# First weight tiles of the second pass on GpSimd, every second low half on VectorE, and attention branch c in steps of two items

## The diff under test

The first four tiles of the second pass are no longer split by ScalarE and VectorE during the picks but by GpSimd after its last fetch. In the loop after them VectorE makes the second and the fourth low half of four, and GpSimd the first and third. In branch c TensorE goes two items a step: transposes of the item before last, both items' scores, a head's value product where one is due, transposes of the last item, and a whole gate chunk, where before it was half a chunk per item. At the last block of the picks TensorE does the due `fore_products` before turning back the block before.

```diff
 def fore_width(t):
-    k0, k1 = FORE_PARTS[t] if t < len(FORE_PARTS) else (0, KD)
-    return (k1 - k0) * P
+    return (FORE_PARTS[t][1] - FORE_PARTS[t][0]) * P
...
-    return [t for t in range(len(FORE_PARTS) + RING) if (TILE_END[t - RING] if t >= RING else W_ROWS_TO + 6 + 2 * t) + lag == n]
+    return [t for t in range(len(FORE_PARTS)) if (TILE_END[t - RING] if t >= RING else W_ROWS_TO + 6 + 2 * t) + lag == n]
...
-                    for n in range(0 if not fore else RING, RING):
+                    for n in range(RING):
                         split(a_.tile0 + n, l, KD, behind_fetch=n + 1 + (RING if up == "up2" else 0))
                     with gp.Fori(0, 10) as i:
                         for j in range(4):
-                            if fore and j == 3:
-
-                                gp.wait_ge(w_low, i + 1)
-                                gp.tensor_tensor(tick[:, 0:1], tick[:, 1:2], tick[:, 1:2], ALU.add).then_inc(w_split.sem, 1)
+                            if fore and j % 2 == 1:
+
+                                gp.wait_ge(w_low, i * 2 + j // 2 + 1)
+                                gp.tensor_tensor(tick[:, j - 1:j], tick[:, 1:2], tick[:, 1:2], ALU.add).then_inc(w_split.sem, 1)
                             else:
                                 rest(a_.tile0 + RING + j, hi + j, KD, i * 4)
...
+            fore_next = 0
             for q in range(WINDOWS):
                 tc, part = divmod(q, 4)
                 if part == 0 and tc > 0:
+                    if tc == NB - 1:
+                        while fore_next < fore_step(q * WINDOW + 2):
+                            fore_products(fore_next)
+                            fore_next += 1
                     turn_back(tc - 1)
...
-                for s in range(18):
-                    if s < 16 and s % 2 == 0:
-                        h, qb = item_c(s)
-                        if s > 1:
-
-                            pe.wait_ge(exp_ready.sem, exp_ready.at(48 + s, l))
+
+                def turn_c(i):
+
+                    pe.wait_ge(prob_ready.sem, prob_ready.at(48 + i + 1, l))
+                    turn_tile(work[:, i % 4, :], l)
+
+                def values_c(h, turns):
+
+                    wait_total(l)
+                    pe.wait_ge(turn_read.sem, turn_read.at(t_base + turns, l))
+                    for b in range(NB):
+                        mm = pe.matmul(total[:], vt[:, b, h * P:(h + 1) * P], pt_c[h % 2][:, b, :], start=b == 0, stop=b == NB - 1)
+                    mm.then_inc(summed.sem, 1)
+
+                for t in range(10):
+                    if 1 <= t <= 8:
+                        turn_c(2 * t - 2)
+                    if t < 8:
+                        h, qb = item_c(2 * t)
+                        if t > 0:
+
+                            pe.wait_ge(exp_ready.sem, exp_ready.at(48 + 2 * t, l))
                         for m in range(2):
                             pe.matmul(score[m][:], qk[:, h + m, qb * P:(qb + 1) * P], qk[:, 6 + h + m, :], start=True, stop=False)
                         for m in range(2):
                             r = 64 * m
                             pe.matmul(score[m][:], qk[r:r + 64, 4 + h // 2, qb * P:(qb + 1) * P], qk[r:r + 64, 10, :],
                                       start=False, stop=True).then_inc(scored.sem, 1)
-                    if s < 16:
-                        linear(AT_L["gate_c"], s // 2, l, normed, share=(s % 2, 2))
-                    if s >= 8 and s % 8 < 2:
-                        h = 2 * (s // 8 - 1) + s % 8
-                        wait_total(l)
-                        pe.wait_ge(turn_read.sem, turn_read.at(t_base + s - 1, l))
-                        for b in range(NB):
-                            mm = pe.matmul(total[:], vt[:, b, h * P:(h + 1) * P], pt_c[h % 2][:, b, :], start=b == 0, stop=b == NB - 1)
-                        mm.then_inc(summed.sem, 1)
-                    if 1 <= s <= 16:
-                        pe.wait_ge(prob_ready.sem, prob_ready.at(48 + s, l))
-                        turn_tile(work[:, (s - 1) % 4, :], l)
+                    if t in (4, 5, 8, 9):
+                        values_c(2 * (t // 4 - 1) + t % 4, 2 * t - 1 if t % 4 == 0 else 2 * t - 2)
+                    if 1 <= t <= 8:
+                        turn_c(2 * t - 1)
+                    if t < 8:
+                        linear(AT_L["gate_c"], t, l, normed)
...
-                        if low:
-                            weight_low(TILES_1 + at_.tile0 + RING + 3, KD, 4, i * 4)
+                            if low:
+                                weight_low(TILES_1 + at_.tile0 + RING + 2 * p + 1, KD, 2 * p + 2, i * 4)
```

More of the change, by code:

```diff
@@ L457, in build @@
         w_loaded = [sem(f"w_loaded{i}") for i in range(RAW_SLOTS)]
-        w_hi = sig("w_hi", len(FORE_PARTS) + RING, 2 * FFN_HI + HI_FIRST + sum(AT_L[s].tiles for s in HI_STAGES))
+        w_hi = sig("w_hi", len(FORE_PARTS), 2 * FFN_HI + HI_FIRST + sum(AT_L[s].tiles for s in HI_STAGES))
         w_split = sig("w_split", TILES_1, TILES_L)
@@ L529, in build @@
         p_gate = sem("p_gate")
-        high_written = sig("high_written", -RING, 2 * RING)
+        high_written = sig("high_written", 0, 2 * RING)
         query_high = sem("query_high")
@@ L896, in ffn @@
                             if n in LOW_ON_DVE:
-                                gp.wait_ge(w_low, 10 + LOW_ON_DVE.index(n) + 1)
+                                gp.wait_ge(w_low, 2 * 10 + LOW_ON_DVE.index(n) + 1)
                                 gp.tensor_tensor(tick[:, 3:4], tick[:, 1:2], tick[:, 1:2], ALU.add).then_inc(w_split.sem, 1)
@@ L1415, in _ @@
                         fore_sums()
-                    for s in range(fore_step(n), fore_step(n + 1)):
-                        fore_products(s)
+                    while fore_next < fore_step(n + 1):
+                        fore_products(fore_next)
+                        fore_next += 1
             turn_back(NB - 1)
```

## The program it belongs to

```python
for l in range(DEPTH_2):
    x = x + 0.5 * swiglu(rms_norm_2(x, ffn1_norm[l]), ffn1_w13[l], ffn1_w2[l])
    h = rms_norm_2(x, mix_norm[l])
    ...
    oc = mla(cq, ckv, ckr, c_q_norm[l], c_w_uq[l], c_kv_norm[l], c_w_ukv[l], cos, sin)
    ...
    gates = jax.nn.sigmoid(h @ w_gate[l] + b_gate[l]).reshape(b, s_len, N_BRANCH, D_MODEL)
    x = x + jnp.sum(gates * proj, axis=2) @ w_out[l]
    x = x + 0.5 * swiglu(rms_norm_2(x, ffn2_norm[l]), ffn2_w13[l], ffn2_w2[l])

def mla(...):
    def block(args):
        qn, qp = args
        sc = (jnp.einsum('bqhd,bkhd->bhqk', qn, k_nope) + jnp.einsum('bqhd,bkd->bhqk', qp, k_pe)).astype(jnp.float32) * scale
        p = jax.nn.softmax(sc, axis=-1).astype(v.dtype)
        return jnp.einsum('bhqk,bkhd->bqhd', p, v)
```

## The kernel as it stood

| | before |
|---|---|
| time, median of 3 | 4204.0 us (4202.61 to 4206.78) |
| profiled execution: time / span | 4203.93 us / 4202.1 us |
| PE busy | 3970.4 us (94%) |
| PEld busy | 2863.1 us (68%) |
| DVE busy | 2291.2 us (55%) |
| POOL busy | 2209.0 us (53%) |
| ACT busy | 1442.9 us (34%) |
| mean granted TensorE clock | 0.982 |

### Its profile

The page is one execution under the profiler, slowest core; times in us unless marked ns, Lnnn a source line. Parts: engine busy times, 40 slices in busy tenths (PEclk is TensorE's granted clock), DMA queues, the critical chain, the costliest instruction groups (busy, mean ns, idle before and its releaser), DMA issues.

```text
span 4202.1 us, 52029 instructions
## 1 busy us (share of the span) xinstructions
PE 3970.4 (94%) x17600; PEld 2863.1 (68%) x17600; DVE 2291.2 (55%) x4421; ACT 1442.9 (34%) x3096; POOL 2209.0 (53%) x2881
## 2 busy tenths in 40 slices
PE   9999988888789999989999999999999999999998
PEld 7877633333336666679867768888888867768887
DVE  8376887887866766555375434321331375434321
ACT  3142322222245444455243323322332143323322
POOL 7646633333333333348835637556665735637654
PEclk9999999899999999999999999999999999999999
DMA  5342799999999999955412313333333312313332
GB/s 149 88 112 71 316 427 427 427 427 427 421 426 421 415 419 423 425 214 178 128 40 71 91 49 102 99 93 99 95 98 94 99 41 71 96 46 105 95 95 75
DMA packets 190865, 839.69 MB, mean 200 GB/s; under 512 B 41744, under 2 KB 44480, under 8 KB 125120
## 3 DMA queue, kind: packets, MB, share of 16 engines
q0 software_dynamic: 73728, 536.90, 30.4%
q1 hardware_dynamic: 91904, 293.46, 22.2%
q10 hardware_dynamic: 25024, 6.69, 0.8%
HBM read 831.47 MB, written 4.59 MB: 199 GB/s over the span
## 4 chain that ended last, share of the span: by engine, by line
PE 70%; DMA 14%; DVE 9%; issue 2%; ACT 2%; POOL 1%; DVEq 1%; ACTq 0%; POOLq 0%; SPq 0%
PE bank L954 17%; PE bank L956 17%; PE bank L955 17%; PE bank L1353 7%; DMA rows_o<-in_peer_uv,of_picks_int 5%; DMA rows_x<-in_peer_uv,of_picks_int 4%; DVE rows_o L2802 1%; PE bank L1048 1%; DMA row_temps<-in_peer_uv,of_picks_int 1%; POOL wl L781 1%; DMA rows_w<-in_peer_uv,of_picks_int 1%; DMA work<-in_peer_uv,of_picks_int 1%; DVE rows_x L2802 1%; DVE rows_w L2802 1%; PE bank L1386 1%
## 5 line engine op out<-in xcount | busy, mean ns | idle before, releaser
L781 POOL TENSOR_TENSOR wl<-raw,wh 128x256 fp32r<-128x256 f32 (+1 forms) x1024 | 824.9, 835 | 246.4 <-ACT wh L2062 221.6
L954 PE MATMUL bank<-xh,wh 128*128 128x512 f32 (+1 forms) x2304 | 881.4, 383 | 3.3 <-POOL wl L781 3.3
L956 PE MATMUL bank<-xh,wl 128*128 128x512 f32 (+1 forms) x2304 | 862.9, 375 | 0.0
L955 PE MATMUL bank<-xl,wh 128*128 128x512 f32 (+1 forms) x2304 | 862.2, 374 | 0.0
L781 POOL TENSOR_TENSOR wl<-raw_more,wh 128x256 fp32r<-128x256 f32 (+1 forms) x812 | 628.0, 804 | 300.3 <-ACT wh L2062 289.7
L954 PEld LDWEIGHTS bank<-xh,wh 128*128 128x128 f32 x2304 | 434.4, 189 | 106.1 <-issue 28.3
L956 PEld LDWEIGHTS bank<-xh,wl 128*128 128x128 f32 x2304 | 434.2, 188 | 79.2
L955 PEld LDWEIGHTS bank<-xl,wh 128*128 128x128 f32 x2304 | 434.8, 189 | 74.3 <-issue 2.2
L1353 PE MATMUL bank<-rows_o,diag 128*128 128x512 f32 x676 | 326.9, 618 | 47.7 <-ACT diag L2018 46.8
L2860 DVE TENSOR_TENSOR work<-bank,rstd 128x512 f32<-128x512 f32 (+1 forms) x184 | 114.9, 627 | 458.0 <-PE bank L956 457.0
L2009 ACT ACTIVATE of_picks<-of_picks 128x1 f32<-128x1 f32 (+1 forms) x302 | 61.2, 203 | 744.4 <-DVE rows_o L2802 257.4
(11 more groups left out here) (585 smaller groups left out, 7991.5 us busy)
## 6 DMA issues: line engine op xcount, KB each, us to landing
raw_more<-in_w_l SPq DMA_DIRECT2D x186, 512.0 KB
raw<-in_w_l SPq DMA_DIRECT2D x182, 512.0 KB
raw<-in_w SPq DMA_DIRECT2D x54, 512.0 KB
raw_more<-in_w_l SPq DMA_DIRECT2D x40, 448.0 KB
raw<-in_w_l SPq DMA_DIRECT2D x40, 448.0 KB
raw_more<-in_w_l SPq DMA_DIRECT2D x28, 256.0 KB
raw<-in_w_l SPq DMA_DIRECT2D x28, 256.0 KB
raw<-in_w SPq DMA_DIRECT2D x20, 256.0 KB
```

The lines of the kernel that those rows point to most:

```text
L781: last = gp.tensor_tensor(wl[:, slot, c], source[:, c], f32(wh[:, slot, c]), ALU.subtract)
L954: pe.matmul(out, wh[:, slot, c], ah, start=k == 0, stop=False)
L955: pe.matmul(out, wh[:, slot, c], al, start=False, stop=False)
L956: mm = pe.matmul(out, wl[:, slot, c], ah, start=False, stop=k == last)
```

## Expected

TensorE was taken to bound the kernel wherever the change acts, except in the tail of the picks, so its waits are paid in full; 4204 + 23 - 1.5 - 3 = 4222.5 us, predicted 4221 us, 8 in 10 between 4209 and 4229.

## Timing with the edit

Run time went up by 0.64%.

The changed kernel takes 4229.09 us (median of 6 runs, 4226.2 to 4232.82), the kernel before 4203.31 us on the same chips: the ratio is 1.0064 with a 95% interval of 1.0053 to 1.0075, so it is slower by about 26 us. The ratio leaves out one slow run of the six of the kernel before (4946.45 us), which its median still counts. The profiled execution took 4226.98 us with a span of 4225.2 us and a mean granted clock of 0.981.

The account below looks back on a forecast made before the run.

Parts of the forecast that it names:

- Direction: Whole kernel: slower at 0.83, within 0.2% at 0.13, faster at 0.04.
- The wait in the plain steps: Branch c, steps 1, 2, 3, 6 and 7: about 1.7 us of idle TensorE each, awaiting VectorE's scaling.
- Step 5: Branch c: VectorE splits head 1 (1.4 us), then reduces and scales (1.5 us); TensorE waits about 3.1 us.
- Whole gate chunks: Branch c: two fewer changes between gate and transposes per step; 16 steps give back about 1.5 us.
- The branch c sum: Branch c: waits of 11.6 us per layer, twice 23 us, less 1.5 us given back by whole chunks.
- The first tiles on GpSimd: End of the picks: four splits on idle GpSimd end near 1825 us, before needed; worth 1 to 2 us.
- the second low half on VectorE: Loop after the picks: shortens its start, where TensorE waits 4.5 us in all; worth 1 to 2 us.

## Review

### Why the prediction was right in its cause and short in its size

In step t of the new order TensorE computes the scores of items 2t and 2t+1; steps 1, 2, 3, 6 and 7 are the plain ones, and a layer's stretch is its time from the first score matmul to the first matmul of the projection.

The main cause of the measured loss of 25.8 us (4203.3 to 4229.1 us) is that TensorE's new order in branch c asks for the transposes of item 2t-1 directly behind the scores of item 2t, while VectorE, left as it was, scales item 2t-1 only after it has waited for those scores and reduced them. The trace shows 22.4 us of new TensorE idle in twelve waits for that scaling, and twice 1.7 us that TensorE lost to a lower clock in the step with the longest of them. With TensorE's branch c changed alone the kernel took 4230.5 us, with everything but that change 4202.1 us, and with the changed kernel's VectorE scaling the item before the wait instead of after it 4205.5 us (the kernel before, run beside these three, took 4202.5 us).

- *Direction: right.* Slower was forecast, with a time of 4221 us and an upper bound of 4229; the time is 4229.1 us, just above that bound and 8 us above the forecast. The forecast's own sum was 4222.5 us; no term is given for the 1.5 us between the two.
- *The wait in the plain steps, forecast as 1.7 us in five steps a layer: right.* The trace has 1.64 us of idle five times a layer, and a step takes 10.99 us where without the wait, with VectorE's order mended, it takes 9.27: 1.72 us each.
- *Step 5, where VectorE must also split a head's value product before that scaling, forecast as 3.1 us: right as a wait, mis-sized as a cost, and this is the step that failed.* The wait is 3.01 us, but behind it TensorE's granted clock fell from 2.4 to 1.2 GHz for 3.4 us in both layers, which costs another 1.7 us. The step takes 17.56 us, and 12.75 us once VectorE scales first and splits the head one item later, so that no wait is left: it costs 4.8 us and not 3.1, for two layers 3.4 us more. The prediction counted idle time only. With the scaling moved and the head's split left where it was, the wait shrank to 2.2 us, the clock stayed at 2.4 GHz, and the step cost 15.15 - 12.75 = 2.4 us. The Trainium skill, page "TensorE: Matmul & The Clock Gate", section "Part 1: The HAM clock gate", says that an idle TensorE falls back to 1.2 GHz and that where the change comes is not tied to the kernel's start; the 0.58 granted behind the wait of 3.01 us agrees with the first, and that the same wait came with 3.4 us at the low level in one layer and 6.8 us in the other, in the kernel with TensorE's branch c changed alone, is in keeping with the second.
- *Whole gate chunks, forecast as 1.5 us back: nearly right.* With both of VectorE's calls moved and all these waits gone a layer's stretch is 90.07 us against 90.69 before, so 1.2 us for two layers.
- *The branch c sum.* 5 x 1.72 + 4.8 - 0.6 = 12.8 us a layer, which is 103.48 - 90.69; twice that is 25.6 us, where 21.5 were forecast.
- *The first tiles on GpSimd and the second low half on VectorE, forecast as 3 us back (1 to 2 us each): the second of the two is the other term that was wrong.* With branch c put back the kernel took 4202.1 us against 4202.5, a ratio of 0.9998 (0.9989 to 1.0008), which is too wide to tell 3 us from nothing; the traces tell more. Over the last 36 of the 2048 matmuls of the picks' sums the four profiled kernels with the new tiles take 21.7 us, and the two with the old ones (the kernel before, and the one with TensorE's branch c changed alone) 24.2: 2.5 us won at the end of the picks. But over the 180 matmuls that begin ten before the second pass's sum of squares and reach into the loop, the new kernels take 27.0 us and the old ones 25.8 and 26.2, so 1.0 us is lost at the start of the loop, where 1 to 2 us were to be won. There GpSimd's low half of the first tile in the loop now runs beside one of VectorE's and takes 3.96 us, where its first two together took 7.13, and TensorE's longest wait grew from 2.5 to 3.3 us, with 3.4 us at 1.2 GHz right behind it in all four; of the two old ones, with waits of 2.5 us there, one had no low clock and a second wait of 0.85 us, the other the low clock and no second wait. That VectorE's half slows GpSimd's was not tried by itself. The traces leave 1.5 us won of the 3 forecast, less than the scatter of the runs (4198.2 to 4204.6 us with branch c put back).
- *A new wait of 4.4 us that the prediction does not name, and that is made up for before the picks end.* At the last block of the picks TensorE now does the due first feed-forward products before turning back the block before, and near 1460 us it waits 4.4 us for VectorE's `fore_work` in all four kernels with that order, where the two others wait 2.7 us for ScalarE's `kept`. From the 513th to the last of the picks' matmuls the four take 1026.1 to 1026.9 us and the two 1028.8 and 1029.0: some 2.5 us apart, which the last 36 make alone, so that the new wait has cost nothing in the end.

The low clock behind the longer wait, in the windows of the changed kernel:

```profile
1838.00:1842.00 4.00, 0.71 (x6) 0.50 (x5) 3.63 (x5) 1.81 (x3) 4.00 (x5) 1.00 0.00 0
1842.00:1845.40 3.40, 3.40 (x18) 3.40 (x18) 2.51 (x3) 2.36 (x3) 3.19 (x4) 0.50 0.76 240
```

### What to carry to other kernels

When the order of one engine's stream is changed, write out beside it what each other in-order stream does before the signal that the new order waits for: here a scaling that needed nothing new stood behind a wait for the newest scores, and moving that one call was worth about 23 us. Price a TensorE wait of some 3 us with the slower clock behind it, not as idle time alone. And a change that rests on fewer switches has little to win (here 0.6 us a layer) where the engine's windows already read as full.

### What the runs showed of the hardware that was not expected

- A TensorE wait of 3.01 us took the clock down for 3.4 us in both layers of the changed kernel, and for 3.4 and 6.8 us in the kernel with TensorE's branch c changed alone (the 6.8 us began 0.9 us before the wait ended); waits of 1.64 us with 9.35 us of work between them, and one of 2.2 us in both layers, did not; four waits of 3.3 us at the start of the loop after the picks did, and of two of 2.50 us there, in the two kernels with the old tiles, one did and one did not. So the same wait of 3.01 us can cost 4.8 or 6.0 us (step 5 took 17.56 and 18.75 us, against 12.75 without a wait).
- Where branch b ends, each profiled execution has the same short waits for ScalarE's copies, yet the low clock came there in layer 0 of the kernel before (6.8 us from 2325.2 us) and in layer 1 of the changed one (6.8 us from 3593.0 us). From the same matmul in branch b to the first scores of branch c layer 0 takes 93.65 us in the one and 90.81 us in the other: two traces of a stretch whose code is the same can differ by 2.8 us, with the clock as the only difference seen.
- VectorE's low half of 128x1024 took 1.22 us in the picks, while GpSimd made none, and 1.52 us in the loop beside GpSimd's. GpSimd's quarter of a low half took 0.70 us (busy time over their number) at the end of the picks, with no low half on VectorE, and 0.92 us in the loop after; in the same window of the kernel before, with some half as many low halves on VectorE, it took 0.86 us. The Trainium skill, page "GPSIMD Engine Reference", section "Specifications", says that the two share their SBUF interfaces and contend when a VectorE instruction has two SBUF inputs, as the low half has; these durations agree, though no run here changes one of the two alone. The rows, over 1860 to 1955 us of the changed kernel:

```profile
L780 POOL TENSOR_TENSOR wl<-raw_more,wh 128x256 fp32r<-128x256 f32 x34 | 34.9, 1055 | 13.9 <-ACT wh L2077 13.9
L780 POOL TENSOR_TENSOR wl<-raw,wh 128x256 fp32r<-128x256 f32 x32 | 26.0, 842 | 8.5 <-ACT wh L2077 8.5
L2911 DVE TENSOR_TENSOR wl<-raw_more,wh 128x1024 fp32r<-128x1024 f32 x8 | 12.1, 1519 | 1.3 <-issue 1.3
```
